# The softmax reciprocals' round through the internal tensor, issued by GpSimd's queue in place of the sync queue

### What does this kernel compute?

```
z = rms_norm(x, g) @ w_in                       # then split: three branches
ya = blocked_attention(aq, ak, av, forget gates)   # stage 0, causal, 8 heads
yc = banded_sink_attention(cq, ck, cv, sink, bias) # stage 1, window 128, 8 heads
yb = blocked_attention(qb, kb, vb)                 # stage 2, latent, 8 heads
    # each: p = softmax(s); out = p @ v, for query blocks of 128 frames
merged = ga * (ya @ w_branch_a) + gb * (yb @ w_branch_b) + gc * (yc @ w_branch_c)
x = x + rms_norm(merged @ w_out, g_mix_post)
```

### What does the change do?

The function `sums_round` moves, with the same transfers and the same semaphores, from SP's stream to GpSimd's, and `rounds_at` goes. GpSimd runs the eight rounds of stages 0 and 1 in a row behind its memsets, and each of the four of stage 2 just ahead of the two additions that belong to chunk pair m, m+1.

```diff
-        def rounds_at(L, c, soon):
-            for a, c0, c1 in STAGES + [(2, ST_B, ST_B + 12)]:
-                for i in range(TB):
-                    place = (H * i + 9) * (c1 - c0) * KT // ATT_STEPS
-                    if c0 + place // KT + RAW + 1 == c and (place % KT < FIRST) == soon:
-                        sums_round(L, a, i)
...
-                rounds_at(L, c, True)
                 if L > 0 or c > 0:
                     load(L, c)
-                rounds_at(L, c, False)
...
     @block.gpsimd
     def _(pool):
+        def sums_round(L, a, i):
+            n = TB * a + i
+            d = rspill[L * 3 * TB + n]
+            pool.wait_ge(rt_ready.sem, rt_ready.at(L, n + 1))
+            pool.sem_inc(pool_turns, 1)
+            for b in range(P // 32):
+                pool.dma_start(d[:, 32 * b:32 * b + 32], rinv_t[32 * b:32 * b + H, :]).then_inc(r_out.sem, 16)
+            pool.wait_ge(r_out.sem, r_out.at(L, 64 * (n + 1)))
+            if L > 0 or n > 0:
+                pool.wait_ge(ytok_ready.sem, ytok_ready.at(L, n))
+            for half in range(2):
+                pool.dma_start(rx[HD * half:HD * half + HD, :].rearrange("p (c t) -> p c t", c=4),
+                             bass.AP(tensor=rspill.tensor, offset=(L * 3 * TB + n) * H * P + half * P,
+                                     ap=[[0, HD], [2 * P, 4], [1, P]])).then_inc(r_in.sem, 16)
...
+            for a in range(2):
+                for i in range(TB):
+                    sums_round(L, a, i)
             for br, c0 in ((1, ST_B), (2, ST_B + 12)):
                 for m in range(KT):
+                    if br == 1 and m % 2 == 0:
+                        sums_round(L, 2, m // 2)
                     c = c0 + 3 * (m // 2) + 2
```

### What does the profiler show before the change?

One profiled execution on the slowest core, in us unless ns is written; L12 is line 12 of the kernel. 1 busy time (PEld: TensorE's weight loads), 2 busy tenths in 40 slices (PEclk: granted clock), 3 DMA queues, 4 the chain that ended last, 5 costly groups with the idle time before them and its releaser, 6 DMA issues.

```text
span 1868.0 us, 26111 instructions
## 1 busy us (share of the span) xinstructions
PE 1851.1 (99%) x9165; PEld 1529.0 (82%) x9165; DVE 1075.5 (58%) x1925; ACT 861.8 (46%) x1493; POOL 109.1 (6%) x88
## 2 busy tenths in 40 slices
PE   9999999999999999999999999999999999999998
PEld 8887888788888888888898878887888888888886
DVE  4754555545677677325757555655446777773266
ACT  4675546633344444214447744465334444442252
POOL 1000000011001111000000000001110111110000
PEclk9999999999999999999999999999999999999999
DMA  6322363124323333333243223532342333333322
GB/s 176 85 75 80 89 122 96 57 85 169 102 73 97 100 94 97 124 91 101 77 141 92 63 80 108 102 87 67 97 160 89 91 101 91 100 93 121 102 79 79
DMA packets 279589, 183.66 MB, mean 98 GB/s; under 512 B 62500, under 2 KB 262464, under 8 KB 279232
## 3 DMA queue, kind: packets, MB, share of 16 engines
q1 hardware_dynamic: 279112, 182.13, 33.7%
q10 hardware_dynamic: 376, 0.21, 0.1%
HBM read 175.68 MB, written 4.46 MB: 96 GB/s over the span
## 4 chain that ended last, share of the span: by engine, by line
PE 96%; DVE 1%; DMA 1%; ACT 1%; issue 1%; SPq 0%; DVEq 0%; ACTq 0%
PE psum L706 87%; PE psum L881 3%; PE psum L916 2%; PE psum L896 2%; PE psum L746 1%; PE psum L873 1%; PE psum L872 1%; PE psum L893 0%; DMA rx<-rspill 0%; DMA xt<-in_x_dram 0%; ACT xnh L1174 0%; PE psum L718 0%; DVE xt L1600 0%; DVE rtmp L1571 0%; DVE kC L1813 0%
## 5 line engine op out<-in xcount | busy, mean ns | idle before, releaser
L706 PE MATMUL psum<-xnh,wh 128*128 128x512 f32 x1392 | 558.7, 401 | 0.6 <-DVE ub L1863 0.4
L706 PE MATMUL psum<-xnh,wl 128*128 128x512 f32 x1392 | 543.2, 390 | 0.0
L706 PE MATMUL psum<-xnl,wh 128*128 128x512 f32 x1392 | 542.5, 390 | 0.0
L1499 DVE TENSOR_TENSOR wl<-raw,wh 128x1024 fp32r<-128x1024 f32 (+1 forms) x272 | 352.3, 1296 | 281.6 <-ACT wh L1160 281.4
L1160 ACT ACTIVATE wh<-raw 128x1024 fp32r<-128x1024 f32 (+1 forms) x272 | 283.9, 1044 | 372.4 <-PE psum L706 355.4
L706 PEld LDWEIGHTS psum<-xnh,wh 128*128 128x128 f32 x1392 | 261.6, 188 | 57.2 <-issue 8.4
L706 PEld LDWEIGHTS psum<-xnh,wl 128*128 128x128 f32 x1392 | 261.2, 188 | 56.0
L706 PEld LDWEIGHTS psum<-xnl,wh 128*128 128x128 f32 x1392 | 261.9, 188 | 47.8
L1652 DVE CUSTOM_DVE_ANT_0 Sp<-psum,ptok 128x128 f32<-128x128 f32 (+3 forms) x128 | 62.7, 491 | 108.9 <-issue 68.1
L706 PE MATMUL psum<-wh,fh 128*128 128x512 f32 x288 | 112.0, 389 | 0.0
L706 PE MATMUL psum<-wh,fl 128*128 128x512 f32 x288 | 112.0, 389 | 0.0
(11 more groups left out here) (282 smaller groups left out, 2858.0 us busy)
## 6 DMA issues: line engine op xcount, KB each, us to landing
raw<-in_w_up_dram SPq DMA_DIRECT2D x88, 512.0 KB, 3.7
raw<-in_w_gate_dram SPq DMA_DIRECT2D x48, 512.0 KB, 3.8
raw<-in_w_down_dram SPq DMA_DIRECT2D x44, 512.0 KB, 3.5
raw<-in_w_in_dram SPq DMA_DIRECT2D x30, 512.0 KB, 3.8
raw<-in_w_out_dram SPq DMA_DIRECT2D x16, 512.0 KB, 3.6
raw<-in_w_ple_gate_dram SPq DMA_DIRECT2D x16, 512.0 KB, 4.0
rx<-rspill SPq DMA_DIRECT2D x48, 128.0 KB, 2.9
raw<-in_w_in_dram SPq DMA_DIRECT2D x16, 260.0 KB, 2.9
```

What stands on the lines that cost most here:

```text
L706: ins = pe.matmul(out, left, right, start=start and n == 0, stop=stop and n == 2)
L1499: dve.tensor_tensor(low[:, 0:n], raw[(L * NCH + c) % RAW][:, 0:n], hi[:, 0:n].bitcast(F32), ALU.subtract).then_inc(w_lo.sem, 1)
```

### What were the times without the change?

| | us |
|---|---|
| median of 3 runs | 1869.37 (1868.76 to 1870.33) |
| the profiled execution's own time | 1869.82 |
| its span, first to last instruction | 1868.0 |
| TensorE busy | 1851.1 (99%) |
| VectorE busy | 1075.5 (58%) |
| ScalarE busy | 861.8 (46%) |
| GpSimd busy | 109.1 (6%) |

### What did the forecast say?

PE was taken as the bound, busy 1851.1 of 1868.0 us. A round's path of 10.5 us in place of 6.45 was to cost 13.5 us in stage 0 of both layers, none elsewhere: about 1883 us, range 1873 to 1912.

### What happened to the run time?

The edit cost 0.79% of the run time.

The changed kernel takes 1884.51 us (median of 4 runs, 1882.27 to 1886.98), the kernel before 1869.85 us in the same comparison (4 runs, 1868.76 to 1871.90). The ratio is 1.0079, with a 95% interval of 1.0063 to 1.0095: slower by 14.7 us. The profiled execution is the slowest of the four, at 1886.98 us with a span of 1885.1.

What follows compares the result with a forecast made beforehand.

Steps and rivals of the forecast that it cites:

- What bounds the kernel, and who is late: PE is busy 1851.1 of 1868.0 us; block 3 of stage 0 already misses its deadline, by 1.08 us.
- What the change takes away: On SP's row, 24 rounds leave; moving loads a little earlier gives 0, at most some 2 us.
- The issues, w = r = 1.1: On GpSimd's queue, each write (w) and read (r) takes 1.1 us to issue; four writes and two reads make 6.6.
- The fixed 3.93 us: A round's path without issues, kept from SP: 0.30 + 0.88 + 0.15 + 2.60 us for start and landings.
- From path to PE: Stage 0, path 10.5 us: PE stands 2.05, none, 0.95 and 4.05 us at blocks 0 to 3; 13.5 both layers.
- the same margins: Stage 0: how late `ytok` may be beyond its window, 2.2, 3.2 and 2.7 us at blocks 0, 1 and 2.
- What a wait of PE costs: At block 3 of stage 0, PE stands for all of the path's difference, 4.05 us, counted at its own length.
- Stages 1 and 2 at 0: Stage 1's `ytok` 2.6 us late but within a margin; stage 2's first addition fits by 0.4 us; both cost 0.
- Rival 1: GpSimd's issues cost what SP's do, path near 6.5 us, no slower: 1868 to 1871 us; chance 0.13.
- Rival 2: GpSimd's issues dearer than its additions, w = 1.3 and r = 2.0, path 13.1 us: 1913 us; chance 0.18.
- Rival 3: VectorE's `wl` subtractions hold up GpSimd's transfers, path some 2 us longer, 12.5: 1903 us; chance 0.11.
- Rival 4: Stage 2: round of block 0 delays GpSimd's first addition, VectorE waits; 5 us in both layers; chance 0.04.

Runs made afterwards that it cites:

- Experiment 1: Changed kernel with only the four rounds of stage 0 of each layer on GpSimd, the others on SP: 1879.55 us against 1869.6.
- Experiment 3: Kernel before, with only block 3 of stage 0 of each layer issued by GpSimd, 2 rounds of 24: 1878.79 us.
- Experiment 5: Changed kernel, with SP waiting until the round's reads have landed before it issues the next load: 1875.77 us, ratio 1.0027.
- Experiment 2: Changed kernel with only the rounds of stages 1 and 2 on GpSimd, those of stage 0 on SP: 1873.07 us, ratio 1.0023.
- Experiment 4: Changed kernel, with block 3 of stage 0 of each layer left to SP: 1877.98 us, ratio 1.0053.
- Experiment 9: Changed kernel with one write of 128x32 in place of four and SP's loads held until the reads have landed: 1873.85 us, ratio 1.0021.
- one write: Changed kernel, with one write of 128x32 in place of four of 8x32 in each round: 1876.47 us, ratio 1.0032.
- experiment 8: Changed kernel, with four added writes per round to a second internal tensor that nobody reads: 1904.96 us, ratio 1.0187.

### Why the prediction came out as it did

It said 1883 us, in 1873 to 1912, and slower with 0.86; measured are 1884.5. That the total is near is luck: issues that were too dear met with costs that it didn't have.

- **What bounds the kernel, and who is late** (right). PE's one large wait is behind block 3 of stage 0, 6.5 us in two times. Experiments 1 and 3 put 10 us into stage 0, and 9 into two rounds.
- **What the change takes away: nothing** (wrong). "Moving loads a little earlier gives 0" is the step that failed most. It was checked against PE's waits for loads, not against what the earlier load would run beside. Experiment 5, which holds the loads until the reads have landed, gives back 8.5 us of the 14.7. In SP's row the load had come behind the reads. That is a weaker shield than experiment 5's, as the late reads of SP's own round in experiments 2 and 4 show, so how much of the 8.5 us SP's order alone was worth isn't shown.
- **The issues, w = r = 1.1** (mis-sized). They measured 0.53 and 0.64, so 4w + 2r = 3.4 us and not 6.6, only a little above SP's. The reason given, that GpSimd's program works about as long on a transfer as on an addition, doesn't hold.
- **The fixed 3.93 us** (mis-sized). They are 0.80 + 1.27 + 2.30 = 4.4 us when nothing crosses, and up to 0.80 + 1.27 + 4.58 = 6.65 when a load does, as at block 2. The text named this as the thing that would make it wrong. The two errors cancel to a mean of 9.2 us in stage 0 of layer 1, against the 10.5 of the sum. The estimate worked out from the Trainium skill's 1 us to the first byte ("DMA: Bandwidth & Descriptors", section "Latency and other measured facts"), 9.9, is nearer, but with the wrong parts: the pitch of issues, for which the 1 us was put, is 0.53.
- **From path to PE** (right in layer 1, short in layer 2). With the measured paths, the same margins give 9.74 - 6.25 - 2.2 = 1.3, 0, 10.01 - 6.86 - 2.7 = 0.45, and 9.02 - 6.54 = 2.5: 4.2 us. The trace has 1.8 + 2.3 = 4.1. In layer 2 the margins give 8.77 - 6.31 - 2.2 = 0.3 and 10.46 - 6.85 - 2.7 = 0.9 for blocks 0 and 2, together 1.2, where the trace has 1.75.
- **What a wait of PE costs** (wrong). It was counted at its own length. Behind block 3 the lower clock adds some 2.5 us in each layer. In the profiled execution this brings the loss in stage 0 from 8 us to 13 (1.76 + 5.02 + 1.75 + 4.82).
- **Stages 1 and 2 at 0** (wrong by 0.6 to 2.4 us a layer). Stage 1's waits for `rx` are 0 to 2.5 us, near the 1 to 2.6 forecast, but they weren't within the margin: behind block 3, where VectorE waits 2.50 and 1.74 us, the program moves by 0.9 and 0.5 (7.96 to 8.85, 16.51 to 16.98). In stage 2 the first addition was in time by the sum, but nobody had asked what it would run beside.

**The rivals.** Rival 1, issues as on SP, was half true: 3.4 us of issues a round against SP's 2.6, but a path of 7.7 and not 6.5 even without loads beside it. It put its own limit at issues of 0.4 to 0.5 us, and they are above, at 0.53 and 0.64. Rival 2 is out: a read takes 641 ns. Rival 3 isn't seen: GpSimd's rows of four writes are 2.08 to 2.23 us and start 0.80 to 0.87 behind the transpose, with a `wl` beside them or not. The one hold comes by count, and in four kernels at one count whatever VectorE runs. Only GpSimd's additions met with VectorE. Rival 4's place was right and its mechanism not: VectorE didn't wait for an addition, it was slowed by it.

**Still open**: the division between crossing loads and clock. Both act at block 3, a shorter path removes both, and no run here held the clock and let the load cross. How much of experiment 5's 8.5 us SP's old order would give back alone, and why SP's reads are late in experiments 2 and 4, are open too. Experiment 9's spread, what makes the queue hold, and the 3 us by which experiments 3 and 4 exceed the whole, are open as well.

### What carries over to other kernels?

When a transfer leaves a queue, ask what its waits there had kept apart. Here more than half of the loss went away when the loads that now run beside it were held back, with the new queue's price unchanged. On a path that already misses its deadline, count each new microsecond of TensorE's standing at up to double, as the clock may follow it down, and look at the granted clock behind the longest wait before summing. A small transfer on GpSimd's queue costs here half a microsecond of its time each, and the first starts half a microsecond later than on SP, so issue fewer of them, not smaller ones.

### What was not expected of the hardware?

- **The clock follows a single wait.** The path of block 3, how far the program moved behind it, and the mean granted clock of the 15 us from 1 us ahead of its `ytok`:

```
kernel, layer                  path    moved   clock
one write, held, layer 1       6.90    0.4     1.00
one write, held, layer 2       8.14    1.3     1.00
loads held, layer 1            7.73    2.8     0.89
loads held, layer 2            8.00    2.4     0.89
block 3 alone, layer 1         9.26    4.2     0.89
changed kernel, layer 1        9.02    5.0     0.77
changed kernel, layer 2        9.18    4.8     0.77
one write, layer 2             9.19    4.9     0.77
all but block 3, layer 2 (SP)  7.90    1.1     1.00
stages 1 and 2, layer 2 (SP)   7.91    2.7     0.89
```

  The path alone doesn't decide: 8.14 kept the full clock in one kernel, 7.73 lost it in another, and in the last two rows, rounds that SP issues, the same path went both ways, with PE standing for 2.49 and 2.41 us in the six microseconds around `ytok`. Nor does a kernel do the same in every run. Of experiment 5's ten runs four lie at 1873.2 to 1874.0 us with a mean clock of 0.997 to 0.999, six at 1875.3 to 1877.2 with 0.995 to 0.997.
- **GpSimd's queue holds once**, for 2.84 us at its 129th transfer in four kernels, for 2.9 in a fifth, and for 1.1 at the 46th with larger writes, in two kernels. In experiment 8 it cost 2.7 us because it fell on a round with a deadline.
- **GpSimd's queue starts late and issues in about half a microsecond.** 0.80 us from the transpose to the first write against SP's 0.30, then 0.52 us for a write of 8 rows, 0.73 for one of 128, and 0.64 for a read. One write of all 128 rows lands 0.7 us later than the last of four small ones (1.94 against 1.27 us behind the issues).
- **A load on another queue stretches a small read.** In stage 0 `ytok` starts 2.2 to 2.6 us behind the reads' issues with the loads held (experiment 5), and 2.7 to 5.0 in blocks 0 to 2 of the changed kernel. At block 3 it is the writes that the load meets, 2.5 us in place of 1.3, and the reads land in 2.3 and 2.5.
- **Two additions on GpSimd beside a subtraction of VectorE** cost it 2.5 us, twice its own length, in layer 1, and 1.5 in layer 2.
